# Modulation products of a two-part transformer: eight row tiles summed on VectorE, partitions summed on TensorE

### What does this kernel compute?

```python
def second_block(x, c, ctx, c_ctx, mod_w, mod_b, ...):
    cond_x, cond_c = jax.nn.silu(c), jax.nn.silu(c_ctx)
    for layer in range(DEPTH):                       # 2
        mx = jnp.split((cond_x @ mod_w[layer] + mod_b[layer])[:, None, :], N_MOD, axis=-1)
        mc = jnp.split(cond_c @ mod_w[layer] + mod_b[layer], N_MOD, axis=-1)      # 9 of 1024
        x = x + 0.5 * mx[2] * swiglu(modulate(rms_norm(x, norm_g[layer, 0]), mx[0], mx[1]), ...)
        xc = xc + 0.5 * mc[2] * swiglu(modulate(rms_norm(xc, norm_g[layer, 0]), mc[0], mc[1]), ...)
        ...                                          # mixer: mx[3..5], mc[3..5]
        x = x + 0.5 * mx[8] * swiglu(modulate(rms_norm(x, norm_g[layer, 2]), mx[6], mx[7]), ...)
        if not last:
            ...                                      # the same for xc
    return rms_norm(x, final_norm_g)
```

### What does the change do?

24 modulation chunks move from part one into the feed-forwards of part two: 12 stay in part one (6 in each pass of its loop, by the old product), 60 stand in the feed-forwards, 12 in each pass of the first layer's two units and 6 in each pass of the second layer's first. There the new function `mod_sum` runs on VectorE: for both conditions it multiplies each of the eight row tiles (128x256) by that condition's column and accumulates, 16 operations a chunk. TensorE then sums over the partitions, two chunks at a time (`add_partitions`, four matmuls a pair), and turns the rows to columns (`turn_rows`) after six chunks. A slot of the ring with a modulation chunk is released by `mod_summed` in place of `mod_full`. The sum of the chunk behind weight chunk k stands in VectorE's order in step k-1, behind the subtraction of weight chunk k+1.

```diff
-MOD_AFTER = [6, 8, 10, 13, 16, 18, 20, 22, 24, 26, 28, 30, 32, 34, 40, 42, 44, 47]
+MOD_AFTER = [10, 14, 18, 22, 26, 30]
...
-FFN_MOD_AFTER = [1, 3, 5, 7, 13, 15]
-FFN_MOD_TURN = (17,)
-FFN_MODS = {(0, 0): (6, 0, 24), (0, 1): (6, 1, 0), (1, 0): (6, 1, 12), (1, 1): (0, 0, 0)}
+FFN_MOD_AFTER = {12: [1, 2, 3, 4, 5, 6, 7, 8, 9, 13, 15, 17], 6: [1, 3, 5, 7, 13, 15], 0: []}
+FFN_MODS = {(0, 0): (12, 0, 12), (0, 1): (12, 1, 0), (1, 0): (6, 1, 24), (1, 1): (0, 0, 0)}
...
-                    sp.wait_ge(mod_full, c.value(mod_full, k + 2))
+                    sp.wait_ge(mod_summed, k + 1)
...
+            def mod_sum(q):
+
+                n = summed[0]
+                summed[0] += 1
+                at = RING_PLACE["mod", n]
+                dve.wait_ge(landed[at % SLOTS], LANDED * (at // SLOTS + 1))
+                if n % 2 == 0 and n >= 4:
+                    dve.wait_ge(sums_used, n // 2 - 1)
+                w = raw[at % SLOTS][:, :].rearrange("p (k n) -> p k n", k=KT)
+                acc2 = [sums[n // 2 % 2][:, 2 * (n % 2) + x, :] for x in range(2)]
+                dve.wait_ge(c.last, c.own())
+                for k in range(KT):
+                    for x in range(2):
+                        signal = mod_summed if k == KT - 1 and x else v_step
+                        if k == 0:
+                            ts(acc2[x], w[:, k, :], cond_cols[:, x, k:k + 1], None, ALU.mult).then_inc(signal, c.did(signal))
+                        else:
+                            dve.wait_ge(v_step, c.value(v_step, c.made[v_step] - (1 if signal is v_step else 0)))
+                            stt(acc2[x], w[:, k, :], cond_cols[:, x, k:k + 1], acc2[x], ALU.mult, ALU.add).then_inc(signal, c.did(signal))
...
+                def sum_mods(k):
+
+                    for q in range(count):
+                        if max(after[q] - 1, 0) == k:
+                            mod_sum(q)
...
                     for t in range(HT):
                         passed()
+                        sum_mods(t if t < HT - 2 else 2 * t - HT + 2)
                         if t in SPLIT_TILES:
                             passed()
+                            sum_mods(2 * t - HT + 3)
...
+            def add_partitions(a):
+
+                pe.wait_ge(mod_summed, c.next(mod_summed, 2))
+                span = P // COL_GROUPS
+                for x in range(4):
+                    mm(bank[2][span * x:span * x + span, 0:256], sel[:, PAIRS - 1 - a:PAIRS - 1 - a + span], sums[pairs[0] % 2][:, x, :],
+                       a == 0, a == PAIRS - 1, sums_used if x == 3 else None)
+                pairs[0] += 1
```

More of the change, by code:

```diff
@@ L108 @@
 MOD_GROUP = 6
-MOD_AFTER = [6, 8, 10, 13, 16, 18, 20, 22, 24, 26, 28, 30, 32, 34, 40, 42, 44, 47]
+MOD_AFTER = [10, 14, 18, 22, 26, 30]
 MODS1 = len(MOD_AFTER)
-MOD_TURN = (20, 32, 50)
-MOD_GROUPS1 = [(0, 12, 0), (0, 12, 6), (1, 6, 24)]
+MOD_TURN = (42,)
+MOD_GROUPS1 = [(0, 6, 0)]
 SP_AHEAD = 6
@@ L182 @@
 assert FFN_CHUNKS % SLOTS == 0
-FFN_MOD_AFTER = [1, 3, 5, 7, 13, 15]
-FFN_MOD_TURN = (17,)
-FFN_MODS = {(0, 0): (6, 0, 24), (0, 1): (6, 1, 0), (1, 0): (6, 1, 12), (1, 1): (0, 0, 0)}
+FFN_MOD_AFTER = {12: [1, 2, 3, 4, 5, 6, 7, 8, 9, 13, 15, 17], 6: [1, 3, 5, 7, 13, 15], 0: []}
+FFN_MODS = {(0, 0): (12, 0, 12), (0, 1): (12, 1, 0), (1, 0): (6, 1, 24), (1, 1): (0, 0, 0)}
 def ffn_stream(unit):
-    out = []
+    out, after = [], FFN_MOD_AFTER[FFN_MODS[unit][0]]
     for k in range(FFN_CHUNKS):
         out.append(("main", k))
-        if k in FFN_MOD_AFTER[:FFN_MODS[unit][0]]:
-            out.append(("mod", FFN_MOD_AFTER.index(k)))
+        if k in after:
+            out.append(("mod", after.index(k)))
     return out
+PAIRS = MOD_GROUP // 2
 HALVES = [slice(0, S), slice(S, 2 * S)]
@@ L248, in ring_order @@
 def ring_order():
-    out, n = [], {"main": 0, "mod": LAYERS * MODS1}
+    out, n = [], {"main": 0, "mod": 0}
     def put(kinds):
@@ L390, in constants @@
     out["cos_2"], out["sin_2"] = (np.tile(fn(ang).astype(f), (4, 1)) for fn in (np.cos, np.sin))
+    out["sel"] = np.tile(np.arange(P // COL_GROUPS + PAIRS - 1) == PAIRS - 1, (P, 1)).astype(f)
+    span, x, cc, a = P // COL_GROUPS, *np.meshgrid(range(2), range(2), range(PAIRS), indexing="ij")
+    out["fold_2"] = np.zeros((P, 2 * MOD_GROUP), f)
+    out["fold_2"][span * (2 * x + cc) + a, 2 * (2 * a + x) + cc] = 1
     out["zero"] = np.zeros((P, 512), f)
@@ L399 @@
                  "cos_a": S, "sin_a": S, "cos_b": S, "sin_b": S}
-PHASE2_CONSTS = {"cos_2": S, "sin_2": S, "win_mask": 2 * S, "zero": 512}
+PHASE2_CONSTS = {"cos_2": S, "sin_2": S, "win_mask": 2 * S, "sel": P // COL_GROUPS + PAIRS - 1, "fold_2": 2 * MOD_GROUP, "zero": 512}
 CONST_AT = {}
@@ L421 @@
             'chunk_used': 72,
-            'd_free': 70,
-            'd_full': 52,
+            'd_free': 56,
+            'd_full': 50,
             'exp_made': 22,
@@ L440 @@
             'm_lo_made': 4,
-            'mod_full': 18,
-            'mod_in': 288,
+            'mod_full': 6,
+            'mod_in': 96,
             'o_hi_made': 9,
@@ L561, in build @@
         mod_rows = at("mod_rows", 93, [P, 256])
+        sums = [t3.rearrange("p a (b n) -> p (a b) n", b=2), at("sums", 88.25, [P, 4, 256])]
         sq1 = at("sq1", 80, [P, KT, S])
@@ L616, in build @@
         cos_a, sin_a, cos_b, sin_b = (const(phase, n) for n in ("cos_a", "sin_a", "cos_b", "sin_b"))
-        cos_2, sin_2, win_mask = (const(phase, n) for n in ("cos_2", "sin_2", "win_mask"))
+        cos_2, sin_2, win_mask, sel, fold_2 = (const(phase, n) for n in ("cos_2", "sin_2", "win_mask", "sel", "fold_2"))
         bank = [nc.alloc_psum_tensor(f"bank{b}", [P, 512], F32) for b in range(8)]
@@ L641, in build @@
         mod_in, mod_full = sem("mod_in"), sem("mod_full")
+        mod_summed, sums_used, rows_copied, cols_full = sem("mod_summed"), sem("sums_used"), sem("rows_copied"), sem("cols_full")
         p_room, p_copied, p_hi_made, p_lo_made = (sem(n) for n in ("p_room", "p_copied", "p_hi_made", "p_lo_made"))
@@ L1368, in mod_row, with add_columns @@
                     copy(mod_rows[:, :], b[:, 0:256]).then_inc(d_free, c.did(d_free))
-            def mod_columns(layer, j, step, first):
-                dve.wait_ge(d_full, c.next(d_full))
-                b = d_bank()
+            def add_columns(layer, j, step, first, b):
                 dve.wait_ge(c.last, c.own())
-                tt(mods[:, layer, bass.ds(j * (4 * step) + 4 * first, 4 * MOD_GROUP)].rearrange("p (q t c) -> p q t c", q=MOD_GROUP, c=2),
+                return tt(mods[:, layer, bass.ds(j * (4 * step) + 4 * first, 4 * MOD_GROUP)].rearrange("p (q t c) -> p q t c", q=MOD_GROUP, c=2),
                    b[:, 0:4 * MOD_GROUP].rearrange("p (t q c) -> p q t c", t=2, c=2),
                    cols_mod[:, layer, bass.ds(j * (2 * step) + 2 * first, 2 * MOD_GROUP)].rearrange("p (q t) -> p q t", t=2).unsqueeze(3)
-                   .to_broadcast([P, MOD_GROUP, 2, 2]), ALU.add).then_inc(d_free, c.did(d_free))
+                   .to_broadcast([P, MOD_GROUP, 2, 2]), ALU.add)
+            summed = [0]
+            def mod_sum(q):
[16 more added lines that the diff above has]
+                            stt(acc2[x], w[:, k, :], cond_cols[:, x, k:k + 1], acc2[x], ALU.mult, ALU.add).then_inc(signal, c.did(signal))
             for i in c.passes("layers", LAYERS):
@@ L1390, in mod @@
                         layer, step, first = MOD_GROUPS1[MOD_TURN.index(m)]
-                        mod_columns(layer, i, step, first)
+                        dve.wait_ge(d_full, c.next(d_full))
+                        add_columns(layer, i, step, first, d_bank()).then_inc(d_free, c.did(d_free))
                     if m in MOD_AFTER:
@@ L1775, in unit_ffn @@
             def unit_ffn(l, which, width, following=None):
+                count, layer, first = FFN_MODS[l, which]
+                after = FFN_MOD_AFTER[count]
+                def sum_mods(k):
+                    for q in range(count):
+                        if max(after[q] - 1, 0) == k:
+                            mod_sum(q)
                 def mod(j, k):
-                    count, layer, first = FFN_MODS[l, which]
                     for g in range(count // MOD_GROUP):
[L1780 to L1783, removed]
+                        if k == after[MOD_GROUP * g + MOD_GROUP - 1]:
+                            dve.wait_ge(sums_used, c.next(sums_used, PAIRS))
+                            dve.wait_ge(c.last, c.own())
+                            copy(mod_rows[:, :], bank[2][:, 0:256]).then_inc(rows_copied, c.did(rows_copied))
+                        if k == after[MOD_GROUP * g + MOD_GROUP - 1] + 1:
+                            dve.wait_ge(cols_full, c.next(cols_full))
+                            add_columns(layer, j, count, first + MOD_GROUP * g, bank[3]).then_inc(v_step, c.did(v_step))
                 def unit_lo(t):
@@ L1799, in unit_ffn @@
                         bump(unit_ready)
-                        mod(j, t if t < HT - 2 else 2 * t - HT + 3)
```

(19 more changed lines are left out.)

### What does the profiler show before the change?

One profiled execution on the slowest core, in us unless ns is written; L12 is line 12 of the kernel. 1 busy time (PEld: TensorE's weight loads), 2 busy tenths in 40 slices (PEclk: granted clock), 3 DMA queues, 4 the chain that ended last, 5 costly groups with the idle time before them and its releaser, 6 DMA issues.

```text
span 2844.3 us, 44340 instructions
## 1 busy us (share of the span) xinstructions
PE 2642.9 (93%) x17820; PEld 2317.6 (81%) x17820; DVE 1565.3 (55%) x2307; ACT 1078.4 (38%) x1427; POOL 0.2 (0%) x4
## 2 busy tenths in 40 slices
PE   7989999998999969999988999999999999887997
PEld 6888899887889968787776688787888777866997
DVE  7677665668766463333375553333453423676655
ACT  3354553435455343222241533222232222345443
POOL 0000000000000000000000000000000000000000
PEclk9999999999999989999999999999999999999998
DMA  7656567565656724444532024444443543532463
GB/s 213 193 170 222 173 201 214 144 199 161 205 181 211 206 83 126 117 135 114 145 82 74 1 60 126 129 123 129 131 112 112 140 126 104 123 71 60 140 188 103
DMA packets 591271, 394.54 MB, mean 139 GB/s; under 512 B 52278, under 2 KB 584660, under 8 KB 590932
## 3 DMA queue, kind: packets, MB, share of 16 engines
q1 hardware_dynamic: 591060, 391.63, 48.1%
HBM read 390.54 MB, written 1.05 MB: 138 GB/s over the span
## 4 chain that ended last, share of the span: by engine, by line
PE 73%; DVE 16%; ACT 5%; issue 3%; DMA 2%; DVEq 0%; SPq 0%; ACTq 0%
PE bank L2048 73%; DVE w_lo L1209 5%; ACT w_hi L858 3%; DMA raw<-in_ffn_w_out 2%; DVE xs L1224 1%; DVE t L1224 1%; DVE t L1221 1%; DVE small L1843 1%; DVE rings L1224 1%; DVE h_lo L1224 1%; DVE gates L1217 0%; ACT xs L862 0%; ACT t L862 0%; ACT gates L862 0%; DVE acc L1217 0%
## 5 line engine op out<-in xcount | busy, mean ns | idle before, releaser
L1209 DVE TENSOR_TENSOR w_lo<-raw,w_hi 128x2048 fp32r<-128x2048 f32 (+3 forms) x337 | 687.4, 2040 | 579.7 <-ACT w_hi L858 576.8
L858 ACT CAST w_hi<-raw 128x2048 fp32r<-128x2048 f32 (+3 forms) x337 | 572.9, 1701 | 780.6 <-PE bank L2048 392.9
L2048 PE MATMUL bank<-h_hi,w_hi 128*128 128x512 f32 (+1 forms) x1688 | 591.3, 350 | 25.4 <-DVE h_lo L1224 14.0
L2048 PE MATMUL bank<-h_lo,w_hi 128*128 128x512 f32 (+1 forms) x1688 | 583.9, 346 | 0.0
L2048 PE MATMUL bank<-h_hi,w_lo 128*128 128x512 f32 (+1 forms) x1688 | 583.0, 345 | 0.0
L2048 PE MATMUL bank<-x_hi,w_hi 128*128 128x256 f32 x1344 | 388.4, 289 | 36.8 <-DVE x_lo L1224 13.2
L2048 PEld LDWEIGHTS bank<-h_hi,w_hi 128*128 128x128 f32 x1688 | 321.8, 191 | 79.3 <-issue 23.5
L2048 PE MATMUL bank<-x_lo,w_hi 128*128 128x256 f32 x1344 | 379.4, 282 | 0.0
L2048 PE MATMUL bank<-x_hi,w_lo 128*128 128x256 f32 x1344 | 379.2, 282 | 0.0
L2048 PEld LDWEIGHTS bank<-h_hi,w_lo 128*128 128x128 f32 x1688 | 321.0, 190 | 39.0
L2048 PEld LDWEIGHTS bank<-h_lo,w_hi 128*128 128x128 f32 x1688 | 321.3, 190 | 37.6
(11 more groups left out here) (282 smaller groups left out, 3587.3 us busy)
## 6 DMA issues: line engine op xcount, KB each, us to landing
raw<-in_ffn_w_in SPq DMA_DIRECT2D x176, 512.0 KB
raw<-in_ffn_w_out SPq DMA_DIRECT2D x64, 704.0 KB
raw<-in_w_in SPq DMA_DIRECT2D x40, 1024.0 KB
xs<-in_mod_w SPq DMA_DIRECT2D x36, 1024.0 KB, 7.5
raw<-in_mod_w SPq DMA_DIRECT2D x36, 1024.0 KB
raw<-in_w_ff_in SPq DMA_DIRECT2D x32, 1024.0 KB
raw<-in_w_ff_out SPq DMA_DIRECT2D x32, 1024.0 KB
raw<-in_w_out SPq DMA_DIRECT2D x8, 1024.0 KB
```

The costliest lines, as they stand in the source:

```text
L858: act.copy(w_hi[s][:, w], raw[at % SLOTS][:, w]).then_inc(hi_made, c.did(hi_made))
L1209: dve.tensor_tensor(w_lo[s][:, w], raw[r][:, w], w_hi[s][:, w].bitcast(F32), ALU.subtract).then_inc(lo_made, c.did(lo_made))
L2048: ins = pe.transpose(o, l, r) if transpose else pe.matmul(o, l, r, start=start, stop=stop)
```

### What were the times without the change?

| | |
|---|---|
| median of three runs | 2849.07 us |
| profiled execution, its span | 2846.07 us, 2844.3 us |
| TensorE busy | 2642.9 us (93%) |
| VectorE busy | 1565.3 us (55%) |
| ScalarE busy | 1078.4 us (38%) |
| moved by DMA | 394.54 MB, mean 139 GB/s |
| granted TensorE clock, mean | 0.976 of full |
| chain that ended last | TensorE 73%, VectorE 16%, ScalarE 5% |

### What did the forecast say?

The prediction took a loop through the ring's slots to set the pace in the first layer's feed-forwards of part two: 220 us lost against 28, 26 and 9 gained, net about 155 us, so 3005 us, range 2935 to 3075.

### What happened to the run time?

Change in run time: +3.4%.

The changed kernel takes 2945.99 us (median of four runs, 2940.11 to 2948.92) against 2848.90 us before on the same chip: a ratio of 1.0341, 95% interval 1.0325 to 1.0356, or 97 us more. The profiled execution has a span of 2942.7 us against 2844.3. TensorE is busy 2632.6 us (89%), VectorE 1922.4 us (65%), ScalarE 1080.0 us (37%); 394.54 MB are moved, as before.

The account below looks back on a forecast made before the run.

Parts of the forecast that it names:

- the loop and not busy time: First layer's two feed-forwards of part two: sum, load, cast and subtraction form one loop, 18.3 us against 10.9; busy time fits.
- The sum of 220 us for the loop: First layer's two feed-forwards of part two: eight turns lose 59 us a pass; after corrections about 55, four passes, 220 us.
- a turn of 18.3 us: One step in those feed-forwards: sum 7.4, load 6.5, cast 1.9, subtraction 2.3, with gaps 18.3 us against TensorE's 10.9.
- The output chunks: In each of the four slow passes, 5 to 10 us more lost, on top of the eight turns' 59 us.
- the chunks prepared ahead: In each of the four slow passes, they cover 7 to 15 us of the 59 us that eight turns lose.
- the products: Modulation products that leave TensorE's work in the starved passes: 26 us gained.
- part one 32.2 us for 28: Part one: 24 modulation chunks leave it, about 28 us gained with their turns.
- the unit with six sums a pass: Third unit: loops in about 21.5 us for two matmul chunks of 21.8, so it holds; 9 us gained.
- the rival that the prediction named: Feed-forwards: loads run ahead of sums as vector operations issue closer; only TensorE savings count, about 2800 us; chance faster 0.08.

### Why was the prediction right, and where its sum was off?

The main cause of the 97 us (2946.0 against 2848.9) is a loop through the three slots of the ring that VectorE's order closes: the weights of chunk k+3 can be loaded only once the modulation chunk in their slot is summed, and the next modulation chunk is summed only once the weights loaded before have been cast and subtracted. A turn of it took 16.4 us in the trace (sum 6.3, issue and load 5.7, cast 1.9, subtraction 2.4) where TensorE needs an estimated 10.9 us for a chunk (48 matmuls, 0.23 us apart). With VectorE's order turned round in each step, the sum ahead of the subtraction, and every operation and byte kept, the kernel took 2798.9 us: 147 us less, and 50 us less than before the change.

- That the loop and not busy time would set the pace: right. VectorE was busy 65% of the two slow units and its work was the same when they fell from 440 and 457 us to 366 and 378 us. The loads aren't the cause: with all of them kept and the sum cut to one row tile of eight, the kernel took 2786.3 us. TensorE's 8 us waits for a pair of sums aren't either: with the pairs one chunk later those waits moved to the next weights and the kernel took 2950.8 us.
- The sum of 220 us for the loop was too large. The prediction went by a turn of 18.3 us; measured are 16.4. The sum of 16 operations took 6.3 us where 7.4 was set from their durations, and the load 5.7 with its issue where 6.5 was set, an estimate from rows of the kernel before in which two megabytes together took 9.9 us from the first issue to the cast. Over eight turns and four passes that is 8 x 4 x 1.9 = 61 us, which is more than the 58 us between the 155 us predicted and the 97 measured. The time lies only 11 us above the lower end of the range stated, 2935 to 3075 us.
- The output chunks were to lose 5 to 10 us more a pass. They lost none: in the first pass of the first unit, counted from the unit's start, the cast of the first output chunk came 42.2 us later than before (151.4 against 109.2) and ScalarE's last square, behind the last output chunk, 40.3 us later (226.5 against 186.3). In the other three passes the output chunks took as long as before within 2 us.
- Against that, the chunks prepared ahead were to cover 7 to 15 us a pass. Eight turns 5.5 us too long are 44 us, less the 26 / 4 = 6.5 us a pass that the products were to give back (no run shows that term by itself): an estimated 37.5. The first passes of the two units lost 40.3 and 41.7 us, so nothing was covered there; the second passes lost 27.6 and 30.2, so an estimated 7 to 10 us were covered there.
- The gains were nearly as forecast: part one 32.2 us for 28, the unit with six sums a pass 10.1 us for 9. The same part one gained 25.1 us in the run with the sum first (1034.3 us against 1059.4), so some 7 us of the 32 differ between runs. With two weight chunks to each sum the loop is no longer than TensorE's work there: TensorE was busy 370 of that unit's 375 us.
- That it could end faster because the operations issue closer than their durations, the rival that the prediction named: they do issue closer (0.41 us apart, 0.48 long), and it cut the loss, but a turn stayed 5.5 us above TensorE's chunk.

The rows behind the count of the output chunks, before (the unit starts at 1059.38) and after (at 1027.18):

```profile
1168.59 1.37 ACT L858 CAST w_hi<-raw 128x1408 fp32r<-128x1408 f32 x1 [3.47 <-PE bank L2048]
1245.64 0.63 ACT L862 ACTIVATE sqt<-xs 128x512 f32<-128x512 f32 x1 [5.04 <-DVEq L1243]
...
1178.62 1.38 ACT L866 CAST w_hi<-raw 128x1408 fp32r<-128x1408 f32 x1 [0.67 <-DMA raw<-in_ffn_w_out]
1253.72 0.64 ACT L870 ACTIVATE sqt<-xs 128x512 f32<-128x512 f32 x1 [5.05 <-DVEq L1251]
```

### What carries over to other kernels?

When work of another kind takes slots of a ring, follow what each slot's release waits for, through the order of the engine that releases it: here 6.3 us of work, behind the subtraction in program order, cost 140 us in two units although its engine was a third idle, and the same work ahead of it cost nothing there. A wait in front of the matmuls names the last link only; the chain of waits over one period shows whether that engine is in the loop at all. And work moved off the busiest engine gained about what it took there in the part that it left (32 us in part one), and lost more where its place in the order of the engine that took it over lengthened a loop.

### What did the runs show of the hardware?

- Fourteen accumulating vector operations of 128x256 float32, in two alternating chains, have a mean duration of 480 ns in the groups by line (the row below) but fill 5.75 us: (5.75 - 0.48) / 13 = 0.41 us from start to start. So they overlap by 0.07 us each, and a sum of durations (6.7 us for the fourteen) is 17% too long. The Trainium skill ("VectorE: DVE Perf Modes", The DRAIN you can't avoid) says that the next operation doesn't start until the pipe is empty, and that one that isn't held back starts earlier; the overlap in this trace agrees with the second.
- After a wait of 7.8 us TensorE's matmuls of 512 columns started 0.43 us apart (1098.00 to 1098.43) and soon 0.23 us apart again (1100.06 to 1100.29): the lower of the two clock levels, 1.2 GHz, and then 2.4. The granted clock was 0.93 over each of the two slow units and 1.00 with the sum first. The Trainium skill ("TensorE: Matmul & The Clock Gate", Wait — 56ns, not 53.3ns?) gives 426.7 and 215.7 ns from start to start for 512 columns at the two levels, and the lower level agrees; at the upper one the gap is a little longer here, 0.23 us. In the chain of waits TensorE had no part in the loop, so the lower clock isn't what made a turn long; no run changed the clock alone.

```profile
L1232 DVE SCALAR_TENSOR_TENSOR sums<-raw,cond_st,sums 128x256 f32<-128x256 f32 x420 | 171.5, 480 | 1.1
```
